# A one-core encoder layer: attention products ordered by array half, and the gates' softplus moved between ScalarE table loads

## The chip, the core and the metric

The kernel runs on one core of a Trainium2 chip. The metric is the device time of one execution in microseconds (us). The kernel before has a median of 1281.41 us over three runs (1281.06 to 1281.77).

## The reference, cut to what matters

One bidirectional encoder layer on 256 tokens of width 1024, all float32: a gated linear attention (GLA) mixer and a Hyena mixer side by side, then a mixture of 32 experts with four per token. What the change touches is the GLA part, for each of 4 heads (keys 128 wide, values 256 wide), in both directions, in chunks of 64 tokens:

```
a2 = a_low.reshape(B, L, 2, GLA_RANK)                                  # rank 16, two directions
logits = einsum('bldr,drk->bldk', a2, gla_gate_w2) + gla_gate_b
log_a = log_sigmoid(logits) / 16
b = cumsum(gc, axis=-2)                                                # inside a chunk
q_t = qc * exp(b) ; k_t = kc * exp(-b) ; k_end = kc * exp(b_last - b)
scores = where(mask, einsum('bhncd,bhnsd->bhncs', q_t, k_t), 0)
o_intra = einsum('bhncs,bhnse->bhnce', scores, vc)
upd = einsum('bhncd,bhnce->bhnde', k_end, vc)                          # one per chunk
state_n+1 = exp(b_last) * state_n + upd_n
o = o_intra + einsum('bhncd,bhnde->bhnce', q_t, state)
```

log_sigmoid(z) is computed as min(z, 0) - ln(1 + exp(-|z|)): the "softplus" of the stages below is the Ln and the subtraction.
The Hyena filter is `h = (sin layers) @ w3 * exp(-t * |decay|)`; its product with w3 is the stage "taps", its exponentials are the stage "decay", and its sums of squares are the stage "energy".

## The kernel before, in words

The program is one list of stages, made by `schedule()` and walked by the TensorE (PE), ScalarE (ACT) and VectorE (DVE) programs alike: each engine does its own part of a stage, in this order, and waits on semaphores for the others. So the list sets the order of work on all three engines, and a late result holds back all that is queued behind its wait on that engine.

The layer's weights come through 4 ring slots ("front"), each of two units. For each unit ACT rounds the weights (stage "parts", a CAST 128x1024 at L1321) once the unit four places earlier has been used, and DVE forms the rest (TENSOR_TENSOR 128x1024 at L1605); PE then does three passes over it, in `token_major` (L794) or `project` (L782). The units are v (8 of them, token major), q (4), k (4), then the 24 blocks of the Hyena projections (hv, hx, h0), then gates and output weights. SP issues the load of a chunk of weights when PE has used the chunk four before it.

The order around the change: second half of v (four units) with "gates" 0 to 3 between them, "softplus", "decay" 0 and 1, q0, q1, four "taps" products, q2, four more, q3, "energy", k0, "sums" 0, k1, k2, k3. Then a round for each head h: "scores" h, two Hyena blocks, "updates" h, two more, "output" h, "sums" h+1, two more.

- "gates" h: PE makes, for head h, four products of 33 rows (16 of rank for each direction and one of bias; the rows of the other direction have zero weights) with 128 columns (L903). ACT takes Abs (L1411) and Exp (L1412) of them. The products stay in their banks for the softplus.
- "softplus": ACT takes one Ln over all heads (L1414, 128x2048); DVE then makes min(z, 0) minus it, 4 times 128x512, from the banks (L1685), which frees the banks.
- "decay": ACT takes Abs of the decays (L1378) and two exponentials of 128x2048 (L1379). "taps" waits for both on DVE (L1654).
- "energy": DVE clears one row (L1661); ACT, which waits for that, takes two Squares of 128x2048 (L1384).
- "sums" h: PE sums the gates over the chunk (L923); ACT copies and takes three exponentials (L1422, L1423, L1425); DVE makes the differences (L1696) and scales q and k (L1703, L1705) and k_end (L1708). "scores" h on PE (L939) waits for the four scaled tiles.
- "updates" h: six products with 64 rows (one chunk) by 256 columns (L957). Chunks of even number lie in partitions 0 to 63, which is the upper half of the array's rows, the others in the lower half.
- "output" h: for each half a of the tokens one product of the masked scores over the full array (L967) and three with the states that write 64 partitions each (L973), so use half of the array's columns.

The banks of PSUM are given out in turn (8 banks, a new tile takes the next one), and PE waits before a new tile until the one before it in that bank has been read. A float32 product appears in the trace as two MATMUL records.

After the layer the experts run (L1076 gate and up, L1094 down): 403 MB of weights stream through 16 slots of 1 MB, and SP issues a load whenever PE has used a slot.

Of the kernel before, what the change touches and what calls it, by code (L numbers as in the profile page):

```python
# [7 lines left out]
ALU = mybir.AluOpType  # L8
ACT = mybir.ActivationFunctionType
# [187 lines left out]
TAP_ORDER = (0, 2, 1, 3)  # L197


def schedule():  # L200
# [9 lines left out]
    v0, v1 = tok("v", 0), tok("v", 1)  # L210
    st = [("xT", n) for n in range(4)] + v0[:1] + [("wa_parts",), ("filter", 1)] + v0[1:] + [("a_low",), ("filter", 2)]
    st += v1[:1] + [("gates", 0), ("gates", 1)] + v1[1:2] + [("gates", 2), ("gates", 3), ("softplus",)]
    st += v1[2:3] + [("decay", 0)] + v1[3:] + [("decay", 1)]
    st += [("proj", "q", 0), ("proj", "q", 1)] + [("taps", 0, c) for c in TAP_ORDER] + [("proj", "q", 2)]
# [87 lines left out]
def build(nc, ins, out):  # L302
    plan, bank_uses = psum_plan()
    with ExitStack() as ctx:
# [3 lines left out]
        def sem(name):  # L308
            return ctx.enter_context(nc.semaphore(name))
# [4 lines left out]
        parts = {**{n: k * SLOT for n, k in ring_parts.items()}, **{n: k for n, k in areas.items() if n != "ring"}}  # L314
# [3 lines left out]
        ring, xn_area, hy_area, v_area, gla_area, tmp_area = (sb(n, [P, size]) for n, size in areas.items())  # L318
# [79 lines left out]
        aT = gatereg[0:2 * RANK + 1, 0:SEQ]  # L398
        w2ext = gatereg[0:2 * RANK + 1, 256:256 + 2 * HEADS * DK].rearrange("p (a n) -> p a n", a=2)
        glog = hy_area[:, :].rearrange("p (h n) -> p h n", h=HEADS)  # L400
        glog4 = hy_area[:, :].rearrange("p (h d a n) -> p h d a n", h=HEADS, d=2, a=TB)
        bs = tmp_area[:, 512:1024].rearrange("p (d t) -> p d t", d=2)
# [112 lines left out]
        ohy_ready = sem("ohy_ready")  # L515
        softplus = sem("softplus")
# [124 lines left out]
        def _(sp):  # L641
# [45 lines left out]
            sp.wait_ge(cleared, 4)  # L687
            for d in range(2):
                sp.dma_start(w2ext[d * RANK:(d + 1) * RANK, d, :], ins["gla_gate_w2"][d]).then_inc(gla_loaded, 16)
                sp.dma_start(w2ext[2 * RANK:2 * RANK + 1, d, :], ins["gla_gate_b"][d:d + 1, :]).then_inc(gla_loaded, 16)  # L690
# [58 lines left out]
        def _(pe):  # L749
            def begin(name):  # L750
                b, g = plan[name]
                if g > 1:
                    pe.wait_ge(tile_read[b], g - 1)
                return banks[b]
# [105 lines left out]
            for stage in STAGES:  # L860
# [33 lines left out]
                elif kind == "gates":  # L894
                    h, = at
                    if h == 0:
                        pe.wait_ge(gla_loaded, 16 * 4)
                        emptied(pe, "a_low")
                    t = begin(f"gates{h}")
# [15 lines left out]
                elif kind == "sums":  # L915
# [3 lines left out]
                    emptied(pe, f"gates{h}")  # L919
# [25 lines left out]
                elif kind == "updates":  # L945
# [7 lines left out]
                    for k, parts in enumerate((((0, 0), (0, 2)), ((0, 1), (1, 1)), ((1, 2),), ((1, 3),))):  # L953
                        t = begin(f"U{h}{k}")
                        for m, (d, n) in enumerate(parts):
                            r = (n % 2) * CHUNK
                            last = pe.matmul(t[:, m * DV:(m + 1) * DV], ketok[r:r + CHUNK, d, n // 2, :],  # L957
                                             vtok[r:r + CHUNK, n // 2, h * DV:(h + 1) * DV], start=True, stop=True)
                        last.then_inc(fill(f"U{h}{k}"), 1)
                elif kind == "output":  # L960
# [4 lines left out]
                    for a in range(TB):  # L965
                        o = a * DV
                        pe.matmul(t[:, o:o + DV], scm[:, a, :], vtok[:, a, h * DV:(h + 1) * DV], start=True, stop=True)  # L967
                        for d in range(2)[::1 - 2 * a]:
                            for n in (2 * a, 2 * a + 1):
                                r = (n % 2) * CHUNK  # L970
                                m = n - 1 if d == 0 else 2 - n
                                if m >= 0:
                                    last = pe.matmul(t[r:r + CHUNK, o:o + DV], qt[:, d, n * CHUNK:(n + 1) * CHUNK],  # L973
                                                     state[:, d, m, :], start=False, stop=True, skip_group_check=True)
# [294 lines left out]
        def _(sc):  # L1269
            steps = [0]  # L1270

            def link(i):
                steps[0] += 1
                i.then_inc(act_step, 1)
                sc.wait_ge(act_step, steps[0])
# [33 lines left out]
            def copy_tile(name, dst, src):  # L1309
                filled(sc, name)  # L1310
                nc.scalar.copy(dst, src).then_inc(empty(name), 1)

            for stage in STAGES:
# [88 lines left out]
                elif kind == "wa_parts":  # L1402
                    sc.wait_ge(wa_loaded, 16)
                    sc.wait_ge(cleared, 6)
                    nc.scalar.copy(w_a_parts[0], w_a).then_inc(wa_hi_ready, 1)
                elif kind == "a_low":
                    copy_tile("a_low", aT[0:2 * RANK, :], bank("a_low")[0:2 * RANK, 0:SEQ])
                elif kind == "gates":
                    h, = at
                    filled(sc, f"gates{h}")  # L1410
                    link(nc.scalar.activation(glog[:, h, :], bank(f"gates{h}")[:, :], ACT.Abs))  # L1411
                    link(nc.scalar.activation(glog[:, h, :], glog[:, h, :], ACT.Exp, scale=-1.0))  # L1412
# [119 lines left out]
        def _(dve):  # L1532
            steps = [0]

            def link(i):
                steps[0] += 1
                i.then_inc(dve_step, 1)
                dve.wait_ge(dve_step, steps[0])
# [5 lines left out]
            nc.vector.memset(gatereg[0:2 * RANK + 1, 0:1280], 0.0).then_inc(cleared, 1)  # L1544
            dve.wait_ge(cleared, 3)
            nc.vector.memset(gatereg[2 * RANK:2 * RANK + 1, 0:SEQ], 1.0).then_inc(cleared, 1)
# [53 lines left out]
            for stage in STAGES:  # L1600
# [411 lines left out]
```

## Time and profile before

| | |
|---|---|
| median of 3 runs | 1281.41 us |
| profiled execution | 1282.5 us |
| its span, first to last instruction | 1280.9 us |
| PE busy in the span | 1184.8 us (93%) |
| DVE / ACT busy | 407.6 us (32%) / 267.1 us (21%) |
| DMA | 455.99 MB, mean 356 GB/s |
| front, up to the experts' first product | about 351 us |
| PE's granted clock, mean | 0.99 |

The span is divided in two stages of different kind. Up to about 351 us the layer's own products run; from there the experts' weights stream at some 428 GB/s. A busy share over the whole span is a mean of the two. Times in the profile are us from the start of the span. "Busy" of PE is not PE at its peak, since its records overlap.

### The profile page before, as it was taken

Reading aid. Unit: us, or ns where it says so; the run is one execution under the profiler, and the core shown is the slowest. Engines: PE = TensorE matmul, PEld = TensorE weight load, DVE = VectorE, ACT = ScalarE, POOL = GpSimd, SP = SyncE. Lnnn points to the kernel's source line nnn. Section 1 sums busy time; section 2 is a strip of 40 time slices with the busy share of each in tenths; the row PEclk is TensorE's granted clock in tenths of the full one; section 3 lists DMA queues with packets and bytes.
Section 4 is the critical chain, followed back from the end, with each engine's and each line's share of the span. In section 5 each row is a group of like instructions: output and inputs, shape, how many; then the busy total and the mean of one; then the engine's idle time right before and its main releaser. Section 6 shows DMA issues by size and latency. Waiting matters only on the chain.

```text
span 1280.9 us, 13970 instructions
## 1 busy us (share of the span) xinstructions
PE 1184.8 (93%) x5960; PEld 611.9 (48%) x5960; DVE 407.6 (32%) x689; ACT 267.1 (21%) x400; POOL 0.2 (0%) x4
## 2 busy tenths in 40 slices
PE   7999999999999999999999888988898898889986
PEld 5799967888743343343334324332432243243322
DVE  6578968756621112112122111111111122111102
ACT  5865545344410010010001001000100010000002
POOL 0000000000000000000000000000000000000000
PEclk9999999999999989999999999999899999999998
DMA  9354425489699999999999999999999999999995
GB/s 325 108 158 132 133 66 165 164 291 334 243 367 429 427 412 427 429 427 427 429 426 428 428 427 428 429 425 428 429 426 429 428 425 431 426 427 429 427 427 224
DMA packets 66507, 455.99 MB, mean 356 GB/s; under 512 B 6825, under 2 KB 23498, under 8 KB 39564
## 3 DMA queue, kind: packets, MB, share of 16 engines
q1 hardware_dynamic: 64724, 454.25, 87.0%
q8 instruction: 49, 0.80, 0.3%
q10 hardware_dynamic: 1720, 0.82, 0.2%
q14 instruction: 14, 0.11, 0.0%
HBM read 454.00 MB, written 1.05 MB: 355 GB/s over the span
## 4 chain that ended last, share of the span: by engine, by line
PE 64%; DMA 29%; DVE 3%; ACT 2%; issue 1%; SPq 0%; DVEq 0%; ACTq 0%
DMA ring<-in_w_gate_up 26%; PE bank L1076 20%; PE bank L1094 12%; PE total L794 7%; PE bank L794 5%; PE total L782 4%; PE bank L782 3%; DMA ring<-in_w_down 3%; PE bank L833 3%; PE bank L1057 1%; PE bank L857 1%; PE bank L1083 1%; ACT xn_area L1487 1%; PE total L1106 1%; PE bank L1000 1%
## 5 line engine op out<-in xcount | busy, mean ns | idle before, releaser
L1076 PE MATMUL bank<-ring,hy_area 128*64 128x512 f32 x2048 | 455.8, 596 | 37.9 <-DMA ring<-in_w_gate_up 37.8
L1076 PEld LDWEIGHTS bank<-ring,hy_area 128*64 128x64 f32 x2048 | 140.5, 137 | 325.8 <-issue 250.0
L1094 PE MATMUL bank<-ring,xn_area 128*64 128x512 f32 x992 | 223.9, 604 | 22.0 <-ACT xn_area L1487 20.2
L1913 DVE TENSOR_SCALAR qk_area<-bank 128x512 f32<-128x512 f32 x32 | 22.1, 692 | 424.9 <-PE bank L1076 424.9
L1094 PEld LDWEIGHTS bank<-ring,xn_area 128*64 128x64 f32 x992 | 69.4, 139 | 155.8 <-issue 126.3
L1483 ACT ACTIVATE qk_area<-qk_area 128x512 f32<-128x512 f32 x32 | 20.2, 631 | 494.6 <-DVE qk_area L1913 494.6
L1926 DVE SCALAR_TENSOR_TENSOR xn_area_r<-bank,tmp_area,xn_area_r 128x512 fp32r<-128x512 f32 x31 | 23.3, 751 | 297.1 <-ACT xn_area_r L1492 297.1
L1605 DVE TENSOR_TENSOR front_r<-ring,slot_r 128x1024 fp32r<-128x1024 f32 x66 | 80.0, 1222 | 37.6 <-ACT slot_r L1321 37.6
L1321 ACT CAST slot_r<-ring 128x1024 fp32r<-128x1024 f32 x66 | 68.9, 1047 | 63.3 <-PE bank L794 29.6
L1492 ACT ACTIVATE xn_area_r<-bank,tmp_area 128x512 fp32r<-128x512 f32 x31 | 21.3, 687 | 223.3 <-PE bank L1094 223.3
L857 PE MATMUL bank<-tmp_area_r 128*128 128x512 f32 x128 | 40.2, 438 | 7.0 <-DVE qk_area L1914 5.3
L794 PE MATMUL total<-front_r,slot_r 128*128 128x512 f32 x112 | 43.8, 391 | 0.0
L1106 PE MATMUL total<-xn_area_r 64*128 64x512 f32 x248 | 37.2, 417 | 0.0
L1487 ACT COPY xn_area<-bank 128x512 f32<-128x512 f32 x31 | 18.1, 585 | 86.1 <-PE bank L1083 86.1
L794 PE MATMUL total<-slot_r 128*128 128x512 f32 x88 | 34.4, 390 | 0.0
L1106 PEld LDWEIGHTS total<-xn_area_r 64*128 64x128 f32 x248 | 21.0, 184 | 27.8 <-issue 25.2
L857 PEld LDWEIGHTS bank<-tmp_area_r 128*128 128x128 f32 x128 | 22.4, 195 | 21.7 <-DVE qk_area L1914 16.2
L794 PE MATMUL bank<-front_r,slot_r 128*128 128x512 f32 x80 | 31.3, 391 | 0.0
L1605 DVE TENSOR_TENSOR front_r<-ring,w_hi_late 128x1024 fp32r<-128x1024 f32 x22 | 26.9, 1223 | 13.8 <-ACT w_hi_late L1321 13.8
L1083 PE MATMUL bank<-tab,qk_area 128*128 128x128 f32 x128 | 23.5, 309 | 6.9 <-DVE qk_area L1921 6.9
L1083 PEld LDWEIGHTS bank<-tab,qk_area 128*128 128x128 f32 x128 | 19.4, 210 | 17.7 <-issue 16.9
L794 PE MATMUL total<-slot_r,xn_area_r 128*128 128x512 f32 x64 | 25.8, 402 | 1.5 <-DVE xn_area_r L1621 1.5
(353 smaller groups left out, 1216.2 us busy)
## 6 DMA issues: line engine op xcount, KB each, us to landing
ring<-in_w_gate_up SPq DMA_DIRECT2D x116, 2048.0 KB, 30.6
ring<-in_w_down SPq DMA_DIRECT2D x58, 2048.0 KB, 33.8
ring<-in_w_in SPq DMA_DIRECT2D x31, 1024.0 KB, 5.5
ring<-in_w_gate_up SPq DMA_DIRECT2D x24, 1024.0 KB, 9.2
ring<-in_w_down SPq DMA_DIRECT2D x11, 1024.0 KB, 9.2
ring<-in_w_branch_gla SPq DMA_DIRECT2D x4, 1024.0 KB, 5.0
ring<-in_w_branch_hy SPq DMA_DIRECT2D x4, 1024.0 KB, 7.9
ring<-in_w_out SPq DMA_DIRECT2D x4, 1024.0 KB, 6.6
```

The costliest lines, as they stand in the source:

```text
L782: last = pe.matmul(t[:, 0:SEQ], w[:, d, :], act[:, d, :], start=(m == 0 and d == 0), stop=(m == 2 and d == DB - 1))
L794: last = pe.matmul(bank(f"{kind}{half}{a}")[:, :], act[:, d, a * P:(a + 1) * P], w[:, i, :], start=(u == 0 and i == 0 and m == 0), stop=(u ...
L833: last = pe.matmul(banks[bank_of][:, i * width:(i + 1) * width], src[:, a, d_cols(d)], moving, start=(m == 0 and a == 0), stop=(m == 1 and ...
L857: pe.matmul(banks[bk][:, :], b_pick[e % 2][:, bk * P:(bk + 1) * P], part, start=(m == 0), stop=(m == 1))
L1076: last = pe.matmul(banks[bk][half * CAP:(half + 1) * CAP, :], xeT[:, j, q, :], slot(where(j))[:, c:c + 512], start=False, stop=(j == GU_CH ...
L1083: last = pe.transpose(banks[3][:, c * P:(c + 1) * P], act[:, c:4 * P:4], ident)
L1094: last = pe.matmul(banks[to][half * CAP:(half + 1) * CAP, :], half_of(turned, f), slot(where(j))[:, c * D + half * 512:c * D + (half + 1) ...
L1106: last = pe.matmul(banks[4 + 2 * a + half], selT[r, q, a * P:(a + 1) * P], part[r, :], start=False, stop=True, skip_group_check=True)
L1321: nc.scalar.copy(unit_hi(j), unit_of(j)).then_inc(w_hi_ready, 1)
L1487: nc.scalar.copy(turned.rearrange("p c s -> p (c s)"), banks[3][:, :]).then_inc(actT_ready, 1)
L1605: nc.vector.tensor_tensor(unit_of(j, as_r["front"]), unit_of(j), unit_hi(j).bitcast(F32), ALU.subtract).then_inc(w_parts_ready, 1)
L1926: nc.vector.scalar_tensor_tensor(out=y[1], in0=banks[at][:, :], scalar=cslot[:, column:column + 1], in1=y[0].bitcast(F32), op0=ALU.mult, o ...
```

## The change

- "gates": the four tiles are no longer heads but (half of the tokens a, direction d). Direction 0 has its 33 rows in partitions 0 to 32 and direction 1 in partitions 64 to 96, each with zeros only in its own block. A tile is one product of 33 rows with 512 columns, so that 4 products stand where 16 stood. ACT copies a_low twice (32x256), the second copy being new. DVE takes min(z, 0) of each tile right behind ACT's Abs, into a scratch area, which frees the bank.
- "softplus" moves from behind the fourth gates to behind q2. Its subtraction reads no bank now, and DVE counts each head into glog_ready, on which "sums" waits in place of the bank. Right behind the Ln an Exp over one column loads the exponential table.
- "decay" so stands behind the gates' exponentials with no other table between them.
- "updates": the six products alternate between upper and lower rows of the array.
- "output": both products over the full array first, then the six half ones, alternating between the column halves. The second full one no longer starts its bank anew.
- Two memsets of 33x512 and two of 1x256 replace one of 33x1280 and one of 1x256; SP waits for two more of the memsets ahead of the gate weights' loads.

```diff
@@ schedule
-    st += v1[:1] + [("gates", 0), ("gates", 1)] + v1[1:2] + [("gates", 2), ("gates", 3), ("softplus",)]
+    st += v1[:1] + [("gates", 0), ("gates", 1)] + v1[1:2] + [("gates", 2), ("gates", 3)]
     st += v1[2:3] + [("decay", 0)] + v1[3:] + [("decay", 1)]
-    st += [("proj", "q", 0), ("proj", "q", 1)] + [("taps", 0, c) for c in TAP_ORDER] + [("proj", "q", 2)]
+    st += [("proj", "q", 0), ("proj", "q", 1)] + [("taps", 0, c) for c in TAP_ORDER] + [("proj", "q", 2), ("softplus",)]
@@ PE, gates
-                    for d in range(2):
-                        for a in range(TB):
-                            o = (d * TB + a) * P
-                            last = pe.matmul(t[:, o:o + P], aT[:, a * P:(a + 1) * P], w2ext[:, d, h * DK:(h + 1) * DK],
-                                             start=True, stop=True)
-                    last.then_inc(fill(f"gates{h}"), 1)
+                    pe.matmul(begin(f"gates{at[0]}")[:, :], aT[d][:, a * P:(a + 1) * P], w2ext[d], start=True,
+                              stop=True).then_inc(fill(f"gates{at[0]}"), 1)
@@ PE, sums
-                    emptied(pe, f"gates{h}")
+                    pe.wait_ge(glog_ready, h + 1)
@@ PE, updates
-                    for k, parts in enumerate((((0, 0), (0, 2)), ((0, 1), (1, 1)), ((1, 2),), ((1, 3),))):
+                    for k, m, d, n, last_of in ((0, 0, 0, 0, 0), (1, 0, 0, 1, 0), (0, 1, 0, 2, 1), (1, 1, 1, 1, 1), (2, 0, 1, 2, 1), (3, 0, 1, 3, 1)):
@@ PE, output
                     for a in range(TB):
-                        o = a * DV
-                        pe.matmul(t[:, o:o + DV], scm[:, a, :], vtok[:, a, h * DV:(h + 1) * DV], start=True, stop=True)
-                        for d in range(2)[::1 - 2 * a]:
-                            for n in (2 * a, 2 * a + 1):
+                        pe.matmul(t[:, a * DV:(a + 1) * DV], scm[:, a, :], vtok[:, a, h * DV:(h + 1) * DV], start=(a == 0),
+                                  stop=True, skip_group_check=True)
+                    for d, n in ((1, 2), (0, 1), (1, 0), (1, 1), (0, 2), (0, 3)):
@@ ACT
                 elif kind == "softplus":
                     nc.scalar.activation(glog, glog, ACT.Ln, bias=small[:, 62:63]).then_inc(softplus, 1)
+                    nc.scalar.activation(small[:, 61:62], small[:, 63:64], ACT.Exp)
@@ DVE
                 elif kind == "softplus":
                     dve.wait_ge(softplus, 1)
+                    for k in range(4):
+                        emptied(dve, f"gates{k}")
                     for h in range(HEADS):
-                        nc.vector.scalar_tensor_tensor(out=glog[:, h, :], in0=bank(f"gates{h}")[:, :], scalar=0.0, in1=glog[:, h, :],
-                                                       op0=ALU.min, op1=ALU.subtract).then_inc(empty(f"gates{h}"), 1)
+                        nc.vector.tensor_tensor(glog[:, h, :], gmin[:, h, :], glog[:, h, :], ALU.subtract).then_inc(glog_ready, 1)
+                elif kind == "gates":
+                    a, d = divmod(at[0], 2)
+                    dve.wait_ge(gate_abs_ready, at[0] + 1)
+                    nc.vector.tensor_scalar(gmin4[:, :, d, a, :], bank(f"gates{at[0]}").rearrange("p (h n) -> p h n", h=HEADS), 0.0, None,
+                                            ALU.min).then_inc(empty(f"gates{at[0]}"), 1)
```

ACT's order from the last exponential of the gates on, before (hy_area holds the gates, ring<-gla_area are the decays, qk_area are q and k, slot_r and w_hi_late are the rounded weights):

```order
L1412 ACTIVATE hy_area<-hy_area 128x512
L1414 ACT_TABLE_LOAD
L1414 ACTIVATE hy_area<-hy_area,small 128x2048
L1321 CAST slot_r<-ring 128x1024
L1378 ACTIVATE gla_area<-gla_area 128x2048
L1379 ACT_TABLE_LOAD
L1379 ACTIVATE ring<-gla_area,tab 128x2048
L1311 COPY v_area<-bank 128x512 x2
```

The same place in the changed kernel, and ACT's order from its copy of q2 on:

```order
L1415 ACTIVATE hy_area<-hy_area 128x4x128
L1319 CAST slot_r<-ring 128x1024
L1376 ACTIVATE gla_area<-gla_area 128x2048
L1377 ACTIVATE ring<-gla_area,tab 128x2048
L1309 COPY v_area<-bank 128x512 x2
...
L1309 COPY qk_area<-total 128x256
L1319 CAST slot_r<-ring 128x1024
L1417 ACT_TABLE_LOAD
L1417 ACTIVATE hy_area<-hy_area,small 128x2048
L1418 ACT_TABLE_LOAD
L1418 ACTIVATE small<-small 128x1
L1309 COPY qk_area<-bank 128x256
```

The Ln and one table load have left the place ahead of the copies of v; the Ln stands behind the cast that follows q2, with a load on either side, ahead of the copy of q3.

DVE's order between the taps' products of the first half of tokens and the row that "energy" waits for, in the changed kernel (L1658 are the taps, L1691 the softplus subtractions, L1665 the cleared row):

```order
L1658 TENSOR_TENSOR ring<-bank,ring 128x512 x3
L1658 TENSOR_TENSOR ring<-total,ring 128x512
L1609 TENSOR_TENSOR front_r<-ring,slot_r 128x8x128
L1691 TENSOR_TENSOR hy_area<-tmp_area,hy_area 128x512 x4
L1658 TENSOR_TENSOR ring<-total,ring 128x512 x2
L1658 TENSOR_TENSOR ring<-bank,ring 128x512 x2
L1609 TENSOR_TENSOR front_r<-ring,w_hi_late 128x8x128
L1665 MEMSET ring 1x1024
```

The four of L1691 are what has come in; before, they stood ahead of all the taps.

PE's order at "output" 0 before, and now:

```order
L967 MATMUL bank<-v_area,tmp_area 128x256
L973 MATMUL bank<-tmp_area 64x256 x3
L967 MATMUL bank<-v_area,tmp_area 128x256
L973 MATMUL bank<-tmp_area 64x256 x3
L923 MATMUL bank<-tab,hy_area 128x128 x4
```

```order
L966 MATMUL bank<-v_area,tmp_area 128x256 x2
L971 MATMUL bank<-tmp_area 64x256 x6
L922 MATMUL bank<-tab,hy_area 128x128 x4
```

The two full products and the six half ones now stand together, with one change of kind between them instead of three.

## Rows read from the trace of the kernel before

**Rows 1.** The page's chain that ended last, shares by engine.

```profile
PE 64%; DMA 29%; DVE 3%; ACT 2%; issue 1%; SPq 0%; DVEq 0%; ACTq 0%
```

**Rows 2.** The chain in order of time: start us, us, what; one piece among the experts.

```profile
635.92 30.20 DMA ring<-in_w_gate_up
```

**Rows 3.** Stretches: busy us by engine, then granted clock, DMA share, GB/s.

```profile
28.00:66.00 38.00, 36.75 (x230) 30.25 (x229) 21.49 (x30) 27.02 (x31) 0.00 (x0) 1.00 0.47 143
...
350.00:360.00 10.00, 9.94 (x55) 4.81 (x55) 1.91 (x6) 1.51 (x4) 0.00 (x0) 1.00 0.97 365
400.00:410.00 10.00, 9.32 (x46) 3.34 (x46) 0.85 (x2) 1.27 (x2) 0.00 (x0) 1.00 1.01 429
...
455.00:470.00 15.00, 14.07 (x60) 6.51 (x61) 0.83 (x3) 1.27 (x2) 0.00 (x0) 0.77 0.97 391
```

**Rows 4.** PE's waits from 28 to 350 us: us in total, times, longest.

```profile
PE bank L913 <- ACT v_area L1311: 1.0, 1, 1.0
```

**Rows 5.** PE in order of time, the gates: start us, us, what.

```profile
30.47 1.16 PE L903 MATMUL bank<-ring 33*128 33x128 f32 x8
...
32.45 0.50 PE L794 MATMUL bank<-slot_r,xn_area_r 128*128 128x512 f32 x1
...
35.40 2.05 PE L903 MATMUL total<-ring 33*128 33x128 f32 x16
```

**Rows 6.** PE in order of time, the taps and q2 between them.

```profile
49.99 1.95 PE L913 MATMUL bank<-ring,tmp_area 64*128 64x512 f32 x6 [1.05 <-ACT v_area L1311]
...
52.36 1.22 PE L782 MATMUL total<-xn_area_r,slot_r 128*128 128x256 f32 x8
...
55.43 1.13 PE L913 MATMUL total<-ring,tmp_area 64*128 64x512 f32 x4
56.39 1.02 PE L913 MATMUL bank<-ring,tmp_area 64*128 64x512 f32 x2
57.61 1.09 PE L913 MATMUL bank<-ring,tmp_area 64*128 64x512 f32 x2 [0.20 <-DVE ring L1654]
58.63 1.19 PE L782 MATMUL bank<-xn_area_r,w_hi_late 128*128 128x256 f32 x8
```

**Rows 7.** PE in order of time, the updates of head 0.

```profile
81.11 1.57 PE L957 MATMUL total<-v_area,tmp_area 64*128 64x256 f32 x12
82.61 1.22 PE L782 MATMUL bank<-xn_area_r,slot_r 128*128 128x256 f32 x8
```

**Rows 8.** PE in order of time, the output of head 0.

```profile
88.42 0.60 PE L967 MATMUL bank<-v_area,tmp_area 128*128 128x256 f32 x2
88.95 1.08 PE L973 MATMUL bank<-tmp_area 128*64 128x256 f32 x6
89.96 0.70 PE L967 MATMUL bank<-v_area,tmp_area 128*128 128x256 f32 x2
...
91.59 1.16 PE L923 MATMUL bank<-tab,hy_area 128*128 128x128 f32 x8
```

**Rows 9.** ACT in order of time: softplus, the cast behind q2, energy.

```profile
40.00 1.28 ACT L1414 ACT_TABLE_LOAD   x1
41.30 2.01 ACT L1414 ACTIVATE hy_area<-hy_area,small 128x2048 f32<-128x2048 f32 x1
...
55.80 1.05 ACT L1321 CAST slot_r<-ring 128x1024 fp32r<-128x1024 f32 x1
...
65.50 1.92 ACT L1384 ACTIVATE gla_area<-ring 128x2048 f32<-128x2048 f32 x1 [2.41 <-DVE ring L1661]
```

**Rows 10.** DVE in order of time, from the last taps to the cleared row.

```profile
61.51 1.28 DVE L1654 TENSOR_TENSOR ring<-bank,ring 128x512 f32<-128x512 f32 x2
63.12 1.23 DVE L1605 TENSOR_TENSOR front_r<-ring,w_hi_late 128x1024 fp32r<-128x1024 f32 x1 [0.33 <-ACT w_hi_late L1321]
64.49 0.91 DVE L1661 MEMSET ring<- 1x1024 f32 x1 [0.15 <-issue]
```

**Rows 11.** The last tile scaled for head 0 (DVE), and the scores that wait for it (PE).

```profile
73.27 0.42 DVE L1705 TENSOR_TENSOR tmp_area<-qk_area,tmp_area 128x256 f32<-128x256 f32 x1
...
73.93 1.06 PE L939 MATMUL bank<-tmp_area 128*128 128x128 f32 x8
```

More of the change, by code:

```diff
@@ L396, in build @@
         junk = tmp_area[:, 1920:2944]
-        aT = gatereg[0:2 * RANK + 1, 0:SEQ]
-        w2ext = gatereg[0:2 * RANK + 1, 256:256 + 2 * HEADS * DK].rearrange("p (a n) -> p a n", a=2)
+        aT = [gatereg[64 * d:64 * d + 2 * RANK + 1, 0:SEQ] for d in range(2)]
+        w2ext = [gatereg[64 * d:64 * d + 2 * RANK + 1, 256:256 + HEADS * DK] for d in range(2)]
         glog = hy_area[:, :].rearrange("p (h n) -> p h n", h=HEADS)
         glog4 = hy_area[:, :].rearrange("p (h d a n) -> p h d a n", h=HEADS, d=2, a=TB)
+        gmin = tmp_area[:, 1536:3584].rearrange("p (h n) -> p h n", h=HEADS)
+        gmin4 = tmp_area[:, 1536:3584].rearrange("p (h d a n) -> p h d a n", h=HEADS, d=2, a=TB)
         bs = tmp_area[:, 512:1024].rearrange("p (d t) -> p d t", d=2)
@@ L515, in build @@
         ohy_ready = sem("ohy_ready")
+        gate_abs_ready = sem("gate_abs_ready")
+        glog_ready = sem("glog_ready")
         softplus = sem("softplus")
@@ L894, in _ @@
                 elif kind == "gates":
-                    h, = at
-                    if h == 0:
+                    a, d = divmod(at[0], 2)
+                    if at[0] == 0:
                         pe.wait_ge(gla_loaded, 16 * 4)
                         emptied(pe, "a_low")
-                    t = begin(f"gates{h}")
-                    for d in range(2):
-                        for a in range(TB):
-                            o = (d * TB + a) * P
-                            last = pe.matmul(t[:, o:o + P], aT[:, a * P:(a + 1) * P], w2ext[:, d, h * DK:(h + 1) * DK],
-                                             start=True, stop=True)
-                    last.then_inc(fill(f"gates{h}"), 1)
+                    pe.matmul(begin(f"gates{at[0]}")[:, :], aT[d][:, a * P:(a + 1) * P], w2ext[d], start=True,
+                              stop=True).then_inc(fill(f"gates{at[0]}"), 1)
                 elif kind == "taps":
@@ L952, in _ @@
                                 emptied(pe, f"v{half}{a}")
-                    for k, parts in enumerate((((0, 0), (0, 2)), ((0, 1), (1, 1)), ((1, 2),), ((1, 3),))):
[L954 to L959, printed above, removed]
+                    for k, m, d, n, last_of in ((0, 0, 0, 0, 0), (1, 0, 0, 1, 0), (0, 1, 0, 2, 1), (1, 1, 1, 1, 1), (2, 0, 1, 2, 1), (3, 0, 1, 3, 1)):
+                        if m == 0:
+                            begin(f"U{h}{k}")
+                        r = (n % 2) * CHUNK
+                        i = pe.matmul(bank(f"U{h}{k}")[:, m * DV:(m + 1) * DV], ketok[r:r + CHUNK, d, n // 2, :],
+                                      vtok[r:r + CHUNK, n // 2, h * DV:(h + 1) * DV], start=True, stop=True)
+                        if last_of:
+                            i.then_inc(fill(f"U{h}{k}"), 1)
                 elif kind == "output":
@@ L1403, in _ @@
                     sc.wait_ge(wa_loaded, 16)
-                    sc.wait_ge(cleared, 6)
+                    sc.wait_ge(cleared, 8)
                     nc.scalar.copy(w_a_parts[0], w_a).then_inc(wa_hi_ready, 1)
                 elif kind == "a_low":
-                    copy_tile("a_low", aT[0:2 * RANK, :], bank("a_low")[0:2 * RANK, 0:SEQ])
+                    filled(sc, "a_low")
+                    for d in range(2):
+                        last = nc.scalar.copy(aT[d][0:2 * RANK, :], bank("a_low")[0:2 * RANK, 0:SEQ])
+                    last.then_inc(empty("a_low"), 1)
                 elif kind == "gates":
[L1409 to L1412, printed above, removed]
+                    a, d = divmod(at[0], 2)
+                    filled(sc, f"gates{at[0]}")
+                    nc.scalar.activation(glog4[:, :, d, a, :], bank(f"gates{at[0]}").rearrange("p (h n) -> p h n", h=HEADS),
+                                         ACT.Abs).then_inc(gate_abs_ready, 1)
+                    sc.wait_ge(gate_abs_ready, at[0] + 1)
+                    link(nc.scalar.activation(glog4[:, :, d, a, :], glog4[:, :, d, a, :], ACT.Exp, scale=-1.0))
                 elif kind == "softplus":
                     nc.scalar.activation(glog, glog, ACT.Ln, bias=small[:, 62:63]).then_inc(softplus, 1)
+                    nc.scalar.activation(small[:, 61:62], small[:, 63:64], ACT.Exp)
                 elif kind == "sums":
@@ L1542, in _ @@
             nc.vector.memset(ones[:, :], 1.0).then_inc(cleared, 1)
-            nc.vector.memset(gatereg[0:2 * RANK + 1, 0:1280], 0.0).then_inc(cleared, 1)
-            dve.wait_ge(cleared, 3)
-            nc.vector.memset(gatereg[2 * RANK:2 * RANK + 1, 0:SEQ], 1.0).then_inc(cleared, 1)
+            for d in range(2):
+                nc.vector.memset(w2ext[d], 0.0).then_inc(cleared, 1)
+                nc.vector.memset(aT[d][2 * RANK:2 * RANK + 1, :], 1.0).then_inc(cleared, 1)
             nc.vector.memset(tmp_area[:, 3584:3840], 0.0).then_inc(cleared, 1)
```

16 lines of the change are left out of this document (8 added, 8 removed).

## The prediction
> **What bounds the kernel now.** I read the page's chain first: 64% of it is PE and 29% DMA [rows 1]. In order of time it is PE from the front up to 635.92 us; from there it steps into the experts' weight transfers, of which the first piece is 30.20 us long [rows 2]. So there are two stages. The windows say how they hang together: the DMA share is 0.97 from 350 us on and 1.01 at 400 us with 429 GB/s [rows 3]. The transfers are saturated from the moment at which PE begins to use the experts' slots, and that moment is set by PE at the end of the front. A microsecond won in the front therefore starts the saturated stream a microsecond earlier, and I carry it to the end one for one. Inside the experts the change does nothing.
>
> The front is PE's: from 28 to 66 us PE is busy 36.75 of 38.00 us [rows 3], and the largest of its waits between 28 and 350 us is 1.0 us, the taps waiting for ACT's copies of v [rows 4]. What counts is so PE's own time, and where PE, made earlier, meets ACT or DVE.
>
> **The slot.** A float32 product is two records. In the updates of head 0, 12 records begin at 81.11 and the next unit begins at 82.61: 1.50 us [rows 7]. A full product of 256 columns takes 0.22 us a record (the two of L967 need 0.53 up to L973, with some 0.1 for the change of kind) [rows 8]. Twelve slots of 0.22 would be 2.6 us; 1.50 is six slots and 0.2 for the changes of kind. So half-array products do run in pairs.
>
> **Updates: nothing.** All twelve records are in pairs already, though the old order is upper, upper, lower, lower, upper, lower. Six slots is the least, so the new order gives 0. The Trainium skill (TensorE: Matmul & The Clock Gate, section "Step-by-step: what each phase is for") says that matmuls stay in program order and only weight loads are pulled ahead. By that rule the old order would need eight slots and the new one would save two slots a head; the row of 1.50 us speaks against it, and the case is a rival below.
>
> **Output: 0.77 us a head.** Before, from L967 at 88.42 to L923 at 91.59 is 3.17 us [rows 8]. The group of three half products at 88.95 takes 1.01 us to the next L967: four slots of 0.22 and 0.1, that is, one pair and one alone, because three can't pair off. Now: four full slots (0.87) and 0.09 for the change; then six half products in three pairs, six slots of 0.216 with 0.15 for the first and the last. That is 0.96 + 1.44 = 2.40, which saves 0.77, and 3.1 us over four heads. All four states are waited for ahead of the first product before and after, so the order adds no wait. Bounds: 0 if the six don't pair beyond what they do now and the changes of kind cost the same; 0.8 if all goes well. I take 0.77, since each of its slots is in a row.
>
> **Gates: 1.85 us.** Sixteen records take 30.47 to 32.45, 1.98 us, and the second sixteen at 35.40 as long [rows 5]. Now each such place is two products of 33 rows by 512 columns, in the two row halves. The nearest row is the pair of taps, 64 rows by 512: 4 records from 55.43 to 56.39, 0.96 us, and 0.09 for the change back: 1.05 [rows 6]. Saved: 2 x 0.93 = 1.85. If they don't pair, four slots of 0.43 and 0.2 make 1.91, and 0.14 is saved in all. I take the pair, since a tile of 33 rows at partition 64 lies in the lower half as one of 64 rows does. ACT's second copy of a_low (32x256) lies in ACT's idle time ahead of the filter's sine. DVE's four minima (0.7 us each by the 128x512 operations of [rows 10]) lie in the 4.5 us in which DVE waited for the Ln.
>
> **Table loads and decays: 2.4 us at the taps.** ACT loses one load, the Ln, and the load that led back to the exponential: 1.28 + 2.01 + 1.28 = 4.57 us ahead of the copies of v [rows 9]. The taps wait 1.05 us for those copies and begin at 49.99 [rows 6]. Unblocked they would begin at 48.87, and with the gates' gain at 47.0; ACT is done by about 45.9, so the wait goes. The first four taps took 2.37 (49.99 to 52.36), the pairs being out of step because of the banks; in step they take 0.53 + 0.43 + 0.43 + 0.52 = 1.91. q2 then ends at 52.0 instead of 55.43: 3.43 us earlier. The second four took 3.20 (55.43 to 58.63) with the fourth waiting for DVE; DVE's first product comes 4.5 us earlier too and is done at about 53.0, so they take 2.34. PE is then 4.3 us ahead.
>
> **Softplus at its new place: a new wait of 2.7 us.** Behind q2 (52.0) ACT copies and casts, which ended 1.42 us after the end of q2 [rows 6, 9]: 53.42. Then a load 1.28 and the Ln 2.01: 56.71. DVE, queued in order, does four subtractions, for which the nearest row is 0.61 a step for 128x512 [rows 10], then the four second taps at 0.61, the weights' rest at 1.15, and the cleared row (0.15 + 0.91): 56.71 + 8 x 0.61 + 1.15 + 1.06 = 63.8, where it was 65.40 [rows 10]. ACT's energy waits for this row (65.50 [rows 9]), and behind energy on ACT stand the copies and exponentials of sums 0, then DVE's scaling, then PE's scores. That chain moves up by only 1.6 us. Before, its last tile was ready at 73.69 and the scores began at 73.93 [rows 11], with 0.24 to spare. Now PE comes at 69.6 and the tile at 72.1 to 72.3: PE waits 2.7 us at the first scores. The second load (1.28) only delays the copy of q3 and the cast behind it to 59.4, which DVE needs at 61.6, so it costs nothing; and "sums" 0 on PE at 60.1 finds its first subtraction done at 57.3. Memsets and SP's longer wait fall in the first 4 us: nothing.
>
> The first subtraction and the minima are operations that the trace doesn't show in that form. At 0.3 us each the subtractions would give 1.2 us back; at 0.75 they cost 0.6 more.
>
> The Trainium skill (ScalarE: Activation LUTs, section "What ACT_TABLE_LOAD costs") gives 2.66 us for a switch, the load and a drain of 1.38. Here the load at 40.00 is followed by the Ln at 41.30, so there is only 1.28. By that rule the Ln would be 1.38 us later and the gain at the scores 0.2 instead of 1.6.
>
> **Sum.** 1.6 at the first scores and 3.1 in the outputs: 4.7 us. The profiled execution took 1282.5 us for a span of 1280.9; it would become 1277.8. The median is 1.1 below that execution: 1281.4 - 4.7 = **1276.7**.
>
> **Rivals.**
> - *No new wait* (energy's chain keeps up because DVE's subtractions are short or the taps overtake): 4.3 + 3.1 = 7.4, 1274.0. Against it: DVE must be 2.7 us faster over operations that it can hardly shorten. Chance 0.08.
> - *The updates gain too* (matmuls in strict order, by the rule above): two slots of 0.216 a head, 1.7 more, 1275.0. The 1.50 us row speaks against it. 0.04.
> - *The gates don't pair* (the change doesn't do what it says on 33 rows): q2 ends only 1.7 us earlier, the scores' chain gains nothing, and 3.0 is left: 1278.4. 0.08.
> - *A load drains* (the page's 1.38): 0.2 + 3.1, 1278.1. 0.04.
> - *The outputs gain nothing*, because the pairs wait for one another within a bank: 1.6, 1279.8. 0.05.
> - *The stream hides it*: the experts' transfers end when they would anyway, 1281.4. For it: PE is ahead of the transfers at 636. Against it: nothing but the front sets the time at which they are saturated. 0.09.
> - *Slower*: the new 2.7 us wait of PE ahead of the scores drops the granted clock, as it drops to 0.77 for 15 us at 455 [rows 3]. That stretch is a loss of 15 x 0.23 = 3.5 us. At the lower of the two levels (1.2 of 2.4 GHz) PE loses 1 us in 2. It decides above 14.6 us at that level, since 4.7 + 2.6 = 7.3; 16 us, from the wait through to the first output, cost 8 and give 1284.7. Against it: the clock stood at 1.00 over 28 to 66 us with the wait of 1.05 in it [rows 3]. 0.04.
>
> **How the numbers follow.** 0.58 is left for the forecast, whose own range is 1275.6 to 1277.8. A measurement of this kernel can tell about 0.2%, 2.6 us, from no change. Faster by more than that (below 1278.8): forecast, no new wait, updates, gates, drain: 0.82. Within it: outputs and stream, 0.14. Slower: 0.04. The range from 1274.0 to 1278.6 takes in the bounds of the subtractions and the rivals down to *no new wait* and up to *the gates don't pair*, and leaves out 0.18.
>
> **What would show it.** Gates: 2 x 4 records of 33x512, 1.05 us a place. Taps with no wait for v. Updates 1.50 us still. Output 2.4 us. Energy's first Square near 63.9 us, and one PE wait of 2 to 3 us ahead of the first scores (L939), for DVE's scaling. PE's first expert product 4.7 us earlier, at 346. I am wrong if the scores of head 0 begin before 71 or after 73.5, if an output takes over 2.7, or if the first expert product is early by 4.7 and the end is not.

## The result and the profile after

Over 20 runs each the changed kernel has a median of 1280.34 us (1277.37 to 1281.36) and the kernel before 1281.4 us. The ratio is 0.9986 (95% interval 0.998 to 0.9992): 1.1 us by the medians, 1.8 us by the ratio (the means, 1279.8 and 1281.6, are as far apart, because the runs of the changed kernel spread downwards). The forecast was 4.7 us, 1276.7. So the sign was right and the size was not: the time lies above the stated range. The profiled execution took 1281.27 us for a span of 1279.7.

PE in order of time in the changed kernel: gates, taps with q2 between them (start us, us, what):

```profile
32.29 0.69 PE L903 MATMUL bank<-ring 33*128 33x512 f32 x1
32.29 0.69 PE L903 MATMUL total<-ring 33*128 33x512 f32 x1
32.82 0.59 PE L903 MATMUL bank<-ring 33*128 33x512 f32 x1
32.83 0.59 PE L903 MATMUL total<-ring 33*128 33x512 f32 x1
33.35 0.50 PE L798 MATMUL bank<-slot_r,xn_area_r 128*128 128x512 f32 x1
...
48.88 1.55 PE L912 MATMUL bank<-ring,tmp_area 64*128 64x512 f32 x5
...
50.79 1.22 PE L786 MATMUL total<-xn_area_r,slot_r 128*128 128x256 f32 x8
...
53.86 1.13 PE L912 MATMUL total<-ring,tmp_area 64*128 64x512 f32 x4
55.78 1.18 PE L786 MATMUL bank<-xn_area_r,w_hi_late 128*128 128x256 f32 x8
```

The two products of 33 rows start in the same hundredth of a microsecond, and twice: a place of gates takes 1.06 us (32.29 to 33.35) where it took 1.98 [rows 5]. The first taps take 1.91 us without a wait, the second 1.92 [rows 6]; their fourth pairs too, 0.4 us better than forecast. But the gates begin at 32.29 and not at 30.47: PE is 1.8 us late ahead of all that was changed. The reason is in the first unit of v:

```profile
11.54 0.80 PE L798 MATMUL total<-slot_r,xn_area_r 128*128 128x512 f32 x1 [0.61 <-DVE xn_area_r L1625]
12.13 0.63 PE L798 MATMUL total<-front_r,slot_r 128*128 128x512 f32 x1
12.56 0.63 PE L798 MATMUL total<-slot_r 128*128 128x512 f32 x1
```

A step is 0.43 us here; at the full level the same record steps by 0.23, as later in the same trace. That is the lower of the two levels (1.2 of 2.4 GHz), for the 12 products of the first v unit, which the profiled execution of before ran at the upper one. The changed kernel's windows give a granted clock of 1.00 there all the same, so here the level is read from the steps.

Then the scores of head 0, PE again:

```profile
70.12 1.10 PE L786 MATMUL total<-slot_r,w_hi_late 128*128 128x256 f32 x8
74.16 1.74 PE L938 MATMUL bank<-tmp_area 128*128 128x128 f32 x8 [2.94 <-DVE tmp_area L1715]
75.69 1.06 PE L763 MATMUL bank<-tab,tmp_area 128*128 128x128 f32 x4
```

and the windows around them (length, busy us by engine, granted clock, DMA share, GB/s):

```profile
71.00:74.00 3.00, 0.22 (x2) 0.02 (x1) 3.00 (x8) 2.67 (x6) 0.00 (x0) 1.00 0.49 108
74.00:78.00 4.00, 3.84 (x20) 3.87 (x21) 4.00 (x6) 3.47 (x6) 0.00 (x0) 0.57 0.53 186
```

The new wait is there, 2.94 us. Behind it the granted clock is 0.57 over 4 us: 1.7 us of PE's time lost (4 x 0.43). The scores took 1.5 us up to L763 (74.16 to 75.69); before, they took 0.9.

ACT and DVE on the chain that sets this wait, one view for each engine:

```profile
55.30 1.28 ACT L1417 ACT_TABLE_LOAD   x1
56.60 2.01 ACT L1417 ACTIVATE hy_area<-hy_area,small 128x2048 f32<-128x2048 f32 x1
...
65.82 1.92 ACT L1382 ACTIVATE gla_area<-ring 128x2048 f32<-128x2048 f32 x1 [4.49 <-DVE ring L1665]
```

```profile
58.64 2.50 DVE L1691 TENSOR_TENSOR hy_area<-tmp_area,hy_area 128x512 f32<-128x512 f32 x4 [1.67 <-ACT hy_area L1417]
61.06 1.28 DVE L1658 TENSOR_TENSOR ring<-total,ring 128x512 f32<-128x512 f32 x2
...
63.45 1.21 DVE L1609 TENSOR_TENSOR front_r<-ring,w_hi_late 128x1024 fp32r<-128x1024 f32 x1
64.82 0.91 DVE L1665 MEMSET ring<- 1x1024 f32 x1 [0.15 <-issue]
```

Read backwards: energy at 65.82 waited for the row cleared at 64.82, which stood behind the weights' rest, the second taps and the subtractions, which waited for the Ln. From the Ln's end to energy it is 7.2 us (58.61 to 65.82), as the working had it (56.71 to 63.8 and the step to ACT).

Updates and output of head 0:

```profile
82.99 1.57 PE L956 MATMUL total<-v_area,tmp_area 64*128 64x256 f32 x12
84.49 1.22 PE L786 MATMUL bank<-xn_area_r,slot_r 128*128 128x256 f32 x8
...
90.30 1.03 PE L966 MATMUL bank<-v_area,tmp_area 128*128 128x256 f32 x4
91.26 1.51 PE L971 MATMUL bank<-tmp_area 128*64 128x256 f32 x12
92.71 1.16 PE L922 MATMUL bank<-tab,hy_area 128*128 128x128 f32 x8
```

The updates take 1.50 us still [rows 7]. The output takes 2.41 us where it took 3.17 [rows 8]: 0.76 a head, forecast 0.77.

The first expert product starts at 349.6 us; before it was 350.8. The span is 1.2 us shorter, and so is the front: the balance is -1.8 at the start, +1.6 from the gates to the scores, -1.7 behind them, +3.1 in the outputs (plus is a gain). The prediction named scores later than 73.5 as a sign of being wrong: they begin at 74.16 here because of the start, and at 71.87 in the second profile of this kernel (e5), which has no such start.

### The profile page after: what moved, and what is told of

Same layout as the page of the kernel before. It is cut to its first block, busy times and chain, and to the rows that moved or that the text cites. A ratio compares the mean times of both kernels' runs of the same rounds, so it can differ in the third digit from the quotient of the medians.

```text
span 1279.7 us, 13932 instructions
## 1 busy us (share of the span) xinstructions
PE 1184.1 (93%) x5936; PEld 610.6 (48%) x5936; DVE 410.2 (32%) x695; ACT 268.5 (21%) x402; POOL 0.2 (0%) x4
## 3 DMA queue, kind: packets, MB, share of 16 engines
HBM read 454.00 MB, written 1.05 MB: 356 GB/s over the span
## 4 chain that ended last, share of the span: by engine, by line
PE 63%; DMA 29%; DVE 4%; ACT 2%; issue 1%; SPq 0%; DVEq 0%; ACTq 0%
DMA ring<-in_w_gate_up 26%; PE bank L1074 20%; PE bank L1092 12%; PE total L798 7%; PE bank L798 5%; PE total L786 3%; PE bank L786 3%; DMA ring<-in_w_down 3%; PE bank L837 3%; PE bank L1055 1%; PE bank L861 1%; PE bank L1081 1%; ACT xn_area L1491 1%; PE total L1104 1%; PE total L998 1%
## 5 line engine op out<-in xcount | busy, mean ns | idle before, releaser
L1092 PE MATMUL bank<-ring,xn_area 128*64 128x512 f32 x992 | 227.5, 612 | 22.1 <-ACT xn_area L1491 20.3
L1609 DVE TENSOR_TENSOR front_r<-ring,w_hi_late 128x1024 fp32r<-128x1024 f32 x22 | 26.9, 1221 | 14.6 <-ACT w_hi_late L1319 14.6
```

Source lines behind the costliest of these rows:

```text
L1092: last = pe.matmul(banks[to][half * CAP:(half + 1) * CAP, :], half_of(turned, f), slot(where(j))[:, c * D + half * 512:c * D + (half + 1) ...
L1609: nc.vector.tensor_tensor(unit_of(j, as_r["front"]), unit_of(j), unit_hi(j).bitcast(F32), ALU.subtract).then_inc(w_parts_ready, 1)
```

## The experiments

All ratios are to the kernel before, in runs of the same chip. In every diff the lines are those of the kernel named.

**Energy behind the sums** (e1_energy_late), from the changed kernel:

```diff
-[("proj", "q", 3), ("energy",), ("proj", "k", 0), ("sums", 0), ("proj", "k", 1)]
+[("proj", "q", 3), ("proj", "k", 0), ("sums", 0), ("energy",), ("proj", "k", 1)]
@@ DVE, sums
                     h, = at
+                    dve.wait_ge(glog_ready, HEADS)
                     emptied(dve, f"sums{h}")
```

> The changed kernel with the stage energy behind sums 0 instead of ahead of k0 (and DVE waiting for all four gate subtractions ahead of its part of sums 0). Theory A (the changed kernel's 2.94 us wait of PE at the first scores comes from energy standing ahead of the sums on ACT, and that wait drops PE's clock to the lower level for 3.4 us): no wait of PE at L939's place, first scores begin about 3 us earlier relative to the first product of v, the records there at full speed; 2.9 + 1.7 = 4.6 us faster than the changed kernel, some 1275.7 (6 us below the kernel before). Theory B (the wait is set by the softplus chain itself, energy was only beside it): the wait stays above 2 us and the time stays at 1280. Theory C (the experts' stream hides the front): the first expert product is earlier but the end is not.

Measured: 1275.69 us (1273.67 to 1276.85), ratio 0.995 (0.9936 to 0.9964), the lowest time beside e11 below. PE and ACT in order of time:

```profile
68.31 1.11 PE L786 MATMUL total<-slot_r,w_hi_late 128*128 128x256 f32 x8
69.25 1.05 PE L938 MATMUL bank<-tmp_area 128*128 128x128 f32 x8
70.14 0.60 PE L763 MATMUL bank<-tab,tmp_area 128*128 128x128 f32 x4
```

```profile
64.43 0.63 ACT L1429 ACTIVATE tmp_area<-tmp_area 128x512 f32<-128x512 f32 x1 [1.47 <-DVE tmp_area L1707]
67.57 1.92 ACT L1382 ACTIVATE gla_area<-ring 128x2048 f32<-128x2048 f32 x1 [2.50 <-DVE ring L1665]
```

No wait at L938, which starts right behind k3, at full speed (0.89 us up to L763). The exponentials of head 0 are done at 65.1 and energy runs after them, where it costs next to nothing: the longest stop of PE between here and the experts that is new is 0.2 us (73.85), and 0.5 us in e11. The scores start 4.7 us earlier than in the kernel before [rows 11], PE's whole lead. Theory A holds, B falls; C falls too, since the first expert product is 7.3 us earlier (343.48) and the span 6.9 us shorter.

**PE kept busy in the wait** (e2_fill), from the changed kernel:

```diff
                     t = begin(f"sc{h}")
+                    for _ in range(3 if h == 0 else 0):
+                        pe.matmul(t[:, :], ident, tab[:, 0:512], start=True, stop=True)
                     pe.wait_ge(qk_scaled, 4 * (h + 1))
```

> The changed kernel with three idle products (identity by 512 columns, 0.86 us each) on PE ahead of its wait for the first scores; their result is written over. Theory A (the clock drops because PE stands idle for 2.9 us): the granted clock stays at 1.00 behind the wait, the scores begin as late as in the changed kernel, and what follows is 1.7 us shorter: 1.7 us faster than the changed kernel. Theory B (the drop is due to something else, such as its place in time): the drop at 74 us stays and the time is that of the changed kernel or a little longer.

Measured: 1277.4 us (1277.04 to 1278.48), ratio 0.9968 (0.9956 to 0.998). PE and the windows:

```profile
68.93 2.74 PE L935 MATMUL bank<-tab 128*128 128x512 f32 x6
71.63 1.16 PE L940 MATMUL bank<-tmp_area 128*128 128x128 f32 x8
72.63 0.60 PE L763 MATMUL bank<-tab,tmp_area 128*128 128x128 f32 x4
```

```profile
71.00:74.00 3.00, 3.00 (x22) 2.37 (x21) 3.00 (x6) 3.00 (x6) 0.00 (x0) 1.00 0.89 294
74.00:78.00 4.00, 4.00 (x36) 4.00 (x35) 3.93 (x9) 2.54 (x4) 0.00 (x0) 1.00 0.02 6
```

The scores still come late, at 71.63 (71.87 in e5), but the clock stays at 1.00. From the first scores to the first expert product it is 273.9 us here (345.49) and 275.4 in both profiles of the changed kernel (349.6 less 74.16, and 347.29 less 71.87 in e5): 1.6 us less. Three products of no use make the kernel faster, because PE doesn't stand idle. The drop was made by the wait, as theory A has it. The kernel with the wait and without the drop is the one that I had forecast. Its median is 1277.4 us for a forecast of 1276.7, and it is 4.1 us faster by the ratio for a forecast of 4.7.

**The output order alone** (e3_output_only): the kernel before with the changed kernel's "output" stage.

> The kernel before with the new order of the output products alone. Theory A: 0.77 us a head, 3.1 us faster than the kernel before (ratio 0.9976), each output 2.4 us instead of 3.17. Theory B (the pairs wait for one another within a bank): output 3.1 us, no difference. Theory C (the stream hides the front): output 2.4 us, time 1281.4.

Measured: 1278.79 us (1277.32 to 1279.79), ratio 0.9975 (0.9965 to 0.9985), 3.2 us by the ratio against 3.1 expected. PE at output 0:

```profile
89.14 1.03 PE L966 MATMUL bank<-v_area,tmp_area 128*128 128x256 f32 x4
...
91.54 1.16 PE L923 MATMUL bank<-tab,hy_area 128*128 128x128 f32 x8
```

2.40 us. This one edit is worth as much as the whole change, or more.

**The update order alone** (e4_updates_only): the kernel before with the changed kernel's "updates" stage.

> The kernel before with the new order of the updates alone. Theory A (PE paired the upper and lower products already): 12 records in 1.50 us still, ratio 1.000. Theory B (products strictly in program order): 1.50 us becomes less, up to 1.7 us faster over four heads, 0.9987.

Measured: 1281.36 us (1280.02 to 1282.69), ratio 0.9997 (0.9988 to 1.0006). PE:

```profile
81.73 1.57 PE L957 MATMUL total<-v_area,tmp_area 64*128 64x256 f32 x12
83.22 1.22 PE L782 MATMUL bank<-xn_area_r,slot_r 128*128 128x256 f32 x8
```

1.49 us in the new order and 1.50 in the old [rows 7]: nothing, as forecast. By the rule of the Trainium skill that was weighed there (TensorE: Matmul & The Clock Gate, "Step-by-step: what each phase is for": matmuls stay in program order) it would be up to 1.7 us less; the measurement decides against it for these six products. This trace shows something more. Its first products of v also ran at the lower level (steps of 0.43 us), and the order of before takes up part of it, PE in order of time:

```profile
50.60 1.95 PE L913 MATMUL bank<-ring,tmp_area 64*128 64x512 f32 x6 [0.24 <-ACT v_area L1312]
```

The wait for v is 0.24 us where it was 1.05 [rows 6]: the late PE meets ACT, which is there by then. PE is 1.42 us later than in the profile of before at the gates (31.89 and 30.47 [rows 5]) and 0.55 us later at the first expert product (351.36 and 350.81).

**The changed kernel once more** (e5_after_again).

> The changed kernel once more, for a second profile and more times beside the others. Theory A (the new wait ahead of the first scores drops the clock every time, for 3.4 us or longer): 2.9 us of wait, slow records behind it again, 1.7 to 3.4 us lost; median 1279 to 1280.5. Theory B (the drop was an accident of the one profiled execution): full speed behind the wait and 1277 to 1278.

Measured: 1278.9 us (1276.78 to 1281.32), ratio 0.9979 (0.997 to 0.9987). This profiled execution had no start at the lower level. PE, then a window:

```profile
11.54 0.50 PE L798 MATMUL total<-slot_r,xn_area_r 128*128 128x512 f32 x1 [0.90 <-DVE xn_area_r L1625]
11.88 0.40 PE L798 MATMUL total<-front_r,slot_r 128*128 128x512 f32 x1
...
71.87 1.76 PE L938 MATMUL bank<-tmp_area 128*128 128x128 f32 x8 [2.36 <-DVE tmp_area L1715]
```

```profile
71.00:74.00 3.00, 2.13 (x11) 2.16 (x12) 3.00 (x7) 3.00 (x7) 0.00 (x0) 0.70 0.90 282
74.00:76.00 2.00, 2.00 (x13) 2.00 (x12) 2.00 (x3) 1.18 (x2) 0.00 (x0) 0.60 0.19 65
```

The first product of v begins at 11.54 in both traces, the gates at 30.00 here and 32.29 there, and the scores at 71.87 and 74.16; the first expert product is at 347.29 and 349.6, and the spans differ by 2.4 us. In the changed kernel the delay of the start, 2.3 us at the gates, is passed on in full. The drop behind the wait is there again (0.9 + 0.8 = 1.7 us lost), so theory A holds as to the drop; its median of at least 1279 was missed by 0.1 us.

**Softplus back in its old place** (e6_softplus_back), from the changed kernel:

```diff
-    st += v1[:1] + [("gates", 0), ("gates", 1)] + v1[1:2] + [("gates", 2), ("gates", 3)]
+    st += v1[:1] + [("gates", 0), ("gates", 1)] + v1[1:2] + [("gates", 2), ("gates", 3), ("softplus",)]
@@
-[("taps", 0, c) for c in TAP_ORDER] + [("proj", "q", 2), ("softplus",)]
+[("taps", 0, c) for c in TAP_ORDER] + [("proj", "q", 2)]
```

> The changed kernel with the softplus stage back behind the fourth gates (its Ln and both loads ahead of the decays, as before; gates, updates and outputs as changed). Theory A (PE's gain in the gates is worth nothing while ACT's copies of v stay where they were): gates 1.05 us a place, then a wait of 2.9 us at the first taps instead of 1.05, scores of head 0 at the time of the kernel before, and a drop of the clock behind that wait; with the outputs' 3.1 us and 0 to 3.4 us lost to the clock 1278.5 to 1281. Theory B (the gates' gain is kept): 1.85 + 3.1 = 5 us faster, 1276.7.

Measured: 1279.85 us (1279.19 to 1283.29), ratio 0.9991 (0.9982 to 1.0). PE at the first taps, and a window:

```profile
50.64 1.95 PE L912 MATMUL bank<-ring,tmp_area 64*128 64x512 f32 x6 [2.30 <-ACT v_area L1309]
```

```profile
50.00:54.00 4.00, 3.36 (x16) 2.03 (x17) 1.22 (x1) 4.00 (x7) 0.00 (x0) 1.00 0.79 245
```

The gates take 1.06 us a place, and PE then waits 2.30 us at the first taps. This profile has a start at the lower level, so it is to be held against e3's, which has one too and the old gates: the scores begin at 74.61 (74.64 in e3) and the first expert product at 348.38 (348.44 in e3). Theory A holds as to the place: PE's gain in the gates is worth nothing as long as ACT brings v when it did. As to the clock it was wrong in this profile. Here PE stood for 2.30 us and the clock stayed at 1.00, while 2.36 us in e5 dropped it. Three of the eleven runs took 1282.2 to 1283.3 us at a lower mean clock (0.981 to 0.985, the others 0.987 to 0.993, and 1279.2 to 1280.2 us); where their clock was lower isn't shown.

**Idle products ahead of the first transposes** (e7_warm_before on the kernel before, e8_warm_late on e1's kernel):

```diff
+            pe.wait_ge(cleared, 2)
+            for _ in range(13):
+                pe.matmul(banks[7][:, 0:P], ones[:, :], ones[:, :], start=True, stop=True)
             pe.wait_ge(tab_loaded, 16)
```

> The kernel before with 13 idle products (128x128, ones by ones) on PE ahead of its first transposes. Theory A (PE's low level at the start lasts until the chip has seen it busy, so that the first products of v run at half speed in some executions): all records of the first v unit at full speed in the profile, and the median 0.5 to 2.5 us lower with a smaller spread. Theory B (the level at the start has nothing to do with PE's work): no difference.

> The changed kernel with energy behind sums 0 and the 13 idle products at the start: both repairs. Theory A: the gains add, 6 us of e1_energy_late and 0.5 to 2.5 of the start, 1273.2 to 1275.2, no wait of PE over 1 us between the first product of v and the experts, first expert product before 343.5 us. Theory B: the start's gain is used up by DVE or ACT in the v units, and the time is e1_energy_late's 1275.7.

Measured: e7 1281.31 us, ratio 1.000 (0.9991 to 1.0009); e8 1276.9 us, 0.9963 (0.9951 to 0.9976). PE in e7:

```profile
1.12 5.03 PE L861 MATMUL total<-ones 128*128 128x128 f32 x26 [1.12 <-DVE ones L1545]
7.02 1.06 PE L870 MATMUL bank<-tab,v_area 128*128 128x128 f32 x8 [0.87 <-DVE v_area L1555]
...
11.68 0.64 PE L794 MATMUL total<-slot_r,xn_area_r 128*128 128x512 f32 x1 [1.92 <-DVE xn_area_r L1624]
12.12 0.63 PE L794 MATMUL total<-front_r,slot_r 128*128 128x512 f32 x1
```

The transposes ran at full speed now (8 records in 1.06 us), but the faster PE then stood for 1.92 us, and the products behind that pause were at the lower level in both profiles. Here the window shows it too, a granted clock of 0.50:

```profile
12.00:14.00 2.00, 2.00 (x6) 1.51 (x6) 1.54 (x3) 0.16 (x2) 0.00 (x0) 0.50 1.15 348
```

The edit took the low stretch out of the transposes and left it in the first v unit. Both expectations of a gain fell.

**The pause bridged too** (e9_bridge_late on e1's kernel, e10_bridge_before on the kernel before), the above and:

```diff
                     last.then_inc(fill(f"xT{at[0]}"), 1)
+                    for _ in range(9 if at[0] == 3 else 0):
+                        pe.matmul(banks[7][:, 0:P], ones[:, :], ones[:, :], start=True, stop=True)
```

> The changed kernel with energy behind sums 0, the 13 idle products ahead of the first transposes, and nine more (0.22 us each at the full level) behind the last transpose, in the 1.9 us in which PE stood idle ahead of the first product of v. Theory A (the pause of 1.9 us drops the clock for the first v unit): every record of v at full speed, first expert product at 341 to 342 us, 1 to 2 us less than energy late alone. Theory B (the drop there is set by time and not by PE's pause): slow records remain and the time is that of energy late alone.

> The kernel before with the same 13 and nine idle products. Theory A: no slow record in the first v unit, 0 to 2 us faster than the kernel before, with a smaller spread, as part of its executions had no slow start. Theory B: no difference.

**e1's kernel beside them** (e11_late_again).

> The changed kernel with energy behind sums 0, once more, beside the two others on the same chip. Theory A: 5 to 6.5 us faster than the kernel before (0.995 to 0.996), no wait of PE over 1.2 us between the first v and the experts; a slow start in the profile or not, as it falls.

Measured: e9 1276.22 us (1273.82 to 1277.14), 0.9956 (0.9942 to 0.9969); e10 1281.03 us, 0.9998 (0.9989 to 1.0007); e11 1276.04 us (1274.29 to 1276.48), 0.995 (0.9936 to 0.9963). PE in e9:

```profile
9.83 2.17 PE L878 MATMUL total<-ones 128*128 128x128 f32 x18
11.76 0.47 PE L798 MATMUL total<-slot_r,xn_area_r 128*128 128x512 f32 x1
12.07 0.39 PE L798 MATMUL total<-front_r,slot_r 128*128 128x512 f32 x1
```

With the pause filled no record of the first v unit is slow, in e9 and e10, while e11's profile again had such a start (first expert product at 344.86 where e9's is at 343.45 and e1's at 343.48). That agrees with theory A on the cause, but doesn't show it: four of the nine profiles without idle products at the start had no slow record either, so two such profiles could be chance. The medians don't show a gain: e9 and e11 lie within 0.2 us, and neither interval excludes 1 us. For the kernel before none is seen either, where ACT's wait takes up more than half of it.

## Why the prediction was wrong, point by point

- *Front and stream, one for one*: right. The first expert product and the span moved together: 1.2 and 1.2 us in the changed kernel, 3.5 and 3.6 in e5, 5.3 and 5.4 in e2, 7.3 and 6.9 in e1. Over all thirteen profiles the part behind the first expert product took 928.3 to 930.5 us, without regard to how early it began, so a single profile can be off by 1 to 2 us in it (e9: 7.4 and 8.7).
- *Outputs, 0.77 a head*: right, 0.76 in the profile, and 3.2 us by themselves (e3).
- *Updates, nothing*: right (e4).
- *Gates, 1.85 us*: right, 2 x 0.92. That they pair at 33 rows is shown by the starts at 32.29.
- *Table loads and decays*: right as to the wait for v, which is gone, and the first taps, 1.91 us. The second four take 1.92 us where 2.34 was forecast.
- *Softplus at its new place*: the wait was forecast at 2.7 us and measured at 2.94 and 2.36; PE comes to the scores 2.06 us earlier than before in e5 (73.93 to 71.87), forecast 1.6. The place and the chain were right. The load took 1.28 us and the Ln started 1.30 us after it, so the drain of 1.38 us that the Trainium skill gives (ScalarE: Activation LUTs, "What ACT_TABLE_LOAD costs") isn't in this trace.
- *The step that failed* is the sum: it counted the new wait only at its length. The rival that the wait drops the clock had a chance of 0.04 and was priced as a case for "slower" alone, from 14.6 us at the lower level on. The argument against it was that a wait of 1.05 us had left the clock at 1.00. But the new wait was forecast at 2.7 us, more than twice as long, and the right form of the term was a small loss that comes with it: 1.7 us in both profiles of the changed kernel, none when PE was kept busy (e2). With it the forecast would have been 3.0 us, 1278.4. The first twenty runs gave 1.8 us by the ratio and the twelve of e5 2.7, with intervals that overlap, so this term is over half of the shortfall of the first runs and most of that in e5; e2, which takes only the drop away, comes within 0.7 us of the forecast.
- *What had no term*: the level at the start. It delays PE at the gates by 2.29 us in the changed kernel (32.29 and 30.00 in e5), by 1.45 in e1's (31.66 in e11 and 30.21) and by 1.42 in the order of before (31.89 in e4 and 30.47). At the first expert product 2.31, 1.38 and 0.55 of it are left. So the changed kernels pass the delay on whole and the order of before takes up 0.9 of it, mostly in the wait for v, which shrinks by 0.8: the removed wait was slack. Half of the difference between the pairs is this slack (with such a start the changed kernel and e4 are 1.8 us apart at the experts, without it e5 and before are 3.5); the other half is that the low stretch was longer in the changed kernel's profile than in e4's. Such a start stands in five of the nine profiles of kernels without products at the start. How often it comes in the other runs isn't measured, the bridged kernels gave no lower median, and the changed kernel itself wasn't bridged, so its share of the missing 2.9 us stays open; the profiled pairs show only what it costs when it comes.

## What to carry to other kernels

A wait that moves to another place in PE's queue isn't only worth its length: ask whether the clock may fall behind it, and whether the removed one was taking up delays from upstream. When a result is moved later, look at what stands in order behind it on each engine: here two Squares that nobody needed yet, and ACT's wait for their row, stood between the late softplus and the first scores. Moving them behind took another 3.7 to 4.6 us off by the ratios (0.995, where the changed kernel has 0.9979 and 0.9986), more than the change itself. Sort half-array products by counting the slots in the trace: three products on two halves leave one alone, six leave none.

## What the runs showed of the hardware that was not expected

- PE paired upper and lower half products also in the order upper, upper, lower, lower: 12 records in 1.50 us, the same as in strictly alternating order (1.49). In both orders the 12 begin two at a time, 0.22 us apart behind the first two.
- Waits of 2.94 and 2.36 us were followed by a granted clock of 0.57 to 0.70 in the windows behind them; one of 2.30 us (e6, at another place) was not. Length alone doesn't decide it here, and these runs don't say what else does.
- The first v unit (12 products) ran at the lower level in some profiles and not in others of the same kernel, with the same start (11.54 us) and with a pause ahead of 0.61 us in the one that was slow and 0.90 in the one that was not.
